# Mixture of experts: overflow tiles moved into the rounds of their experts, with weights addressed by a register

### Which function is being tuned?

```python
def hier_moe(h, w_rg, b_rg, w_re, b_re, w1e, w3e, w2e):     # h: 256 x 1024
    ...                                    # group by softmax, top 2 of its 8 experts
    for e in range(N_EXPERTS):             # 32
        he = jax.nn.silu(t @ w1e[e]) * (t @ w3e[e])          # 1024 -> 256
        out = out + cw[:, e:e + 1] * (he @ w2e[e])           # 256 -> 1024
```

### What does the change do?

There are still 12 rounds and 47 tiles. Rounds 0 and 1 hold four experts each. Each later round has a tile 0 (a further tile, of any expert) and two or three resident experts; five of the rounds with two have also a spare tile 3 at the end. The 15 further tiles are handed to the experts that overflow so that, where it can be, the tile lies in the round of its own expert; then TensorE reads its weights from the expert's slots at an address in a register, and the index of the load lies out of bounds. Otherwise the load goes to one of three fixed places, one for each part x, which is used again every round. The ring has 17 slots, and tile 0 has none of it.

```diff
-QUADS = N_EXP // 4
-MORE = 15
-ROUNDS = (0, 1, 2, 8, 3, 9, 4, 10, 5, 11, 6, 7)
-WSLOTS = 20
+EXPERTS = (4, 4, 2, 2, 2, 2, 2, 2, 3, 3, 3, 3)
+OWN = 2
+SPARE = (2, 3, 4, 5, 6)
+WSLOTS = 17
+def fixed(i):
+    if i < OWN:
+        return tuple(range(EXPERTS[i]))
+    return tuple(range(1, EXPERTS[i] + 1)) + ((3,) if i in SPARE else ())
 def tiles(i):
-    return (0, 1, 2, 3) if ROUNDS[i] != 11 else (0, 1, 2)
+    return fixed(i) if i < OWN else (0,) + fixed(i)
...
         def landed(i, x):
...
-            return sem, before + 16 * sum(4 for u in range(i % 3, i + 1, 3) if ROUNDS[u] < QUADS)
+            return sem, before + 16 * sum(EXPERTS[u] for u in range(i % 3, i + 1, 3))
+        def landed_again(i, x):
+            n = sum(1 for u, _ in further() if u <= i)
+            return (d_md, 16 * n) if x == 2 else (d_mgu, 32 * n)
...
         def weights(q, i, x):
             q.wait_ge(*landed(i, x))
-            return [place(loads.index((i, x, j))) for j in tiles(i)]
+            if i >= OWN:
+                q.wait_ge(*landed_again(i, x))
+            return {j: place(loads.index((i, x, j))) for j in fixed(i)}
+        def dynamic(pe, q, i):
+            n = 3 * (i - OWN)
+            q.wait_ge(v_mr, 9)
+            return [pe.value_load(spots_i[:, n + x:n + x + 1], min_val=0, max_val=BIGW - SLOT) for x in range(3)]
+        def moving(w, spot, x, j, c):
+            return BIG[:, bass.ds(spot[x] + c, 512)] if j not in w else w[j][:, c:c + 512]
...
             for i in range(1, NR):
-                pe_gate_up(pe, q, i, 0)
+                last, spot = spot, dynamic(pe, q, i) if i >= OWN else None
+                pe_gate_up(pe, q, i, 0, spot)
                 pe_turn_hidden(pe, q, i - 1)
-                pe_gate_up(pe, q, i, 1)
+                pe_gate_up(pe, q, i, 1, spot)
...
         def pool_experts(pool, q):
-            q.wait_ge(v_mr, 9)
-            for m, (i, x, j) in enumerate(loads):
-                k = 4 * (ROUNDS[i] - QUADS) + j
-                if k >= 0:
-                    place_free(q, m)
-                    pool.indirect_dma_start(place(m), ...)
+            q.wait_ge(v_mr, 10)
...
+            for i in range(OWN, NR + 1):
+                for x in (0, 1, 2):
+                    u = i - (x == 2)
+                    for k, (r, j) in enumerate(further()):
+                        if r != u:
+                            continue
+                        if j:
+                            m = loads.index((u, x, j))
+                            place_free(q, m)
+                            out = place(m)
+                        else:
+                            if u > OWN:
+                                q.wait_ge(*read(u - 1, x))
+                            out = BIG[:, again_at(x):again_at(x) + SLOT]
+                        pool.indirect_dma_start(out, ...)
```

More of the change, by code:

```diff
@@ L30, with expert, further @@
 SRING = 5
+BIGW = 55240
 N_EXP = 32
-QUADS = N_EXP // 4
-MORE = 15
-ROUNDS = (0, 1, 2, 8, 3, 9, 4, 10, 5, 11, 6, 7)
-NR = len(ROUNDS)
-WSLOTS = 20
-def tiles(i):
-    return (0, 1, 2, 3) if ROUNDS[i] != 11 else (0, 1, 2)
+EXPERTS = (4, 4, 2, 2, 2, 2, 2, 2, 3, 3, 3, 3)
+NR = len(EXPERTS)
+OWN = 2
+SPARE = (2, 3, 4, 5, 6)
+FAR = 4096
+WSLOTS = 17
[3 more added lines that the diff above has]
+    return tuple(range(1, EXPERTS[i] + 1)) + ((3,) if i in SPARE else ())
+def tiles(i):
+    return fixed(i) if i < OWN else (0,) + fixed(i)
+def expert(i, j):
+    if i in SPARE and j == 3:
+        return None
+    return sum(EXPERTS[:i]) + j - (i >= OWN)
+def further():
+    return [(i, j) for i in range(OWN, NR) for j in ((0, 3) if i in SPARE else (0,))]
 def expert_loads():
@@ L50, in expert_loads @@
             if i < NR:
-                o.extend([(i, x, j) for j in tiles(i)])
+                o.extend([(i, x, j) for j in fixed(i)])
         if i:
-            o.extend([(i - 1, 2, j) for j in tiles(i - 1)])
+            o.extend([(i - 1, 2, j) for j in fixed(i - 1)])
     return o
@@ L215, in build @@
         at = {order[i]: n for n, i in enumerate(split_slots)}
+        with ExitStack() as c2:
+            BIG = c2.enter_context(nc.sbuf_tensor("BIG", [P, BIGW], F32))
         EXTRA = sb("EXTRA", [P, SLOT])
@@ L248, in build @@
             WL = c2.enter_context(nc.sbuf_tensor("WL", [P, SRING, SLOT], F32R))
+        with ExitStack() as c2:
+            c2.enter_context(nc.sbuf_tensor("XGAP", [P, 8192], F32))
+            XWR = c2.enter_context(nc.sbuf_tensor("XWR", [P, 8, 128], F32))
         with ExitStack() as c2:
@@ L303, in build @@
         v_wk, a_wk, p_wk = signals("v_wk a_wk p_wk")
-        (v_ev,) = signals("v_ev")
+        v_ev, g_own = signals("v_ev g_own")
         p_mr, v_mr, a_mr, g_mr = signals("p_mr v_mr a_mr g_mr")
@@ L2545, in build @@
         ne, xe, oc, shf = [table(32) for _ in range(4)]
-        fv = table(16)
-        near, far = [table(4 * n).rearrange("p (s a r) -> p s a r", s=2, a=2) for n in (8, 4)]
+        fv = table(15)
+        near, far = [table(4 * n).rearrange("p (s a r) -> p s a r", s=2, a=2) for n in (NR, NR - OWN)]
         M = table(12)
-        wrow, wrow0 = [table(48).rearrange("p (k x) -> p k x", x=3) for _ in range(2)]
-        wrows = table(48).bitcast(U32)
-        col1, e32, kvec, idv, first = table(128), table(32), table(16), table(12), table(12)
+        wrow, wrow0 = [table(45).rearrange("p (k x) -> p k x", x=3) for _ in range(2)]
+        wrows = table(45).bitcast(U32)
+        col1, e32, kvec, idv, first = table(128), table(32), table(15), table(NR), table(NR)
+        first_far, turn_of, less32, lim, zc, half_, mid_, resid = table(NR - OWN), table(32), table(32), table(1), table(32), table(32), small[:, 160:192], small[:, 192:224]
+        gap = small[0:1, 224:296].rearrange("p (x e) -> p x e", x=3)
+        spots = small[0:1, 296:326].rearrange("p (x n) -> p x n", x=3)
+        spare_at = small[0:1, 326:329].unsqueeze(2)
+        rsum = small[:, 329:339]
+        spots_i = small[0:1, 96:126].bitcast(I32)
         warm3 = small[:, 491:492]
         EQ = RG[:, 0:512]
-        cmp = EQ.rearrange("p (k e) -> p k e", k=16)
+        cmp = EQ[:, 0:480].rearrange("p (k e) -> p k e", k=15)
         S12, C12 = RG[:, 512:1024], RG[:, 1024:1536]
@@ L2560, in build @@
         second = AR[:, 9216:9472].rearrange("p (a n) -> p a n", a=2)
-        XWR = AR[:, 8192:9216].rearrange("p (k s) -> p k s", k=8)
         HT = acc.rearrange("p b (c s) -> p b c s", c=2)
@@ L2571, in pool_tables @@
             pool.iota(col1, [[1, 128]], base=1, channel_multiplier=0, allow_small_or_imprecise_dtypes=True)
[L2572 to L2575, removed]
@@ L2576, in pool_tables @@
-            pool.iota(idv, [[128, 12]], base=1, channel_multiplier=1, allow_small_or_imprecise_dtypes=True).then_inc(*q.up(g_mr))
+            for out, pattern, base, cm in (
+                (e32[:, 0:8], [[32, 8]], 0, 0),
+                (e32[:, 8:20], [[128, 6], [32, 2]], 256 + 32, 0),
+                (e32[:, 20:32], [[128, 4], [32, 3]], 1024 + 32, 0),
+                (turn_of[:, 0:8], [[0, 8]], -1, 0),
+                (turn_of[:, 8:20], [[2, 6], [0, 2]], 0, 0),
+                (turn_of[:, 20:32], [[1, 4], [0, 3]], 11, 0),
+                (less32, [[1, 32]], -32, 0),
+                (kvec, [[1, 15]], 0, 0),
+                (first, [[128, NR]], 0, 0),
+                (first_far[:, 0:6], [[64, 6]], FAR, 0),
+                (first_far[:, 6:10], [[32, 4]], FAR + 32 * 11, 0),
+                (wrow0, [[0, 15], [128, 3]], 128 * row0 + 384 * 32, 1),
+                (idv, [[128, NR]], 1, 1),
+            ):
+                pool.iota(out, pattern, base=base, channel_multiplier=cm, allow_small_or_imprecise_dtypes=True).then_inc(*q.up(g_own))
@@ new lines, in pool_tables @@
+            q.own()
+            pool.iota(idv[0:32, 2:8], [[64, 6]], base=FAR + 1, channel_multiplier=1, allow_small_or_imprecise_dtypes=True).then_inc(*q.up(g_own))
+            pool.iota(idv[0:32, 8:12], [[32, 4]], base=FAR + 32 * 11 + 1, channel_multiplier=1, allow_small_or_imprecise_dtypes=True).then_inc(*q.up(g_own))
+            pool.iota(idv[96:128, 2:7], [[64, 5]], base=FAR + 32 + 1, channel_multiplier=1, allow_small_or_imprecise_dtypes=True).then_inc(*q.up(g_own))
+            for i in range(OWN, NR):
+                for j in fixed(i):
+                    e = expert(i, j)
+                    if e is not None:
+                        for x in range(3):
+                            pool.memset(gap[:, x, e - 8:e - 7], float(place_at(loads.index((i, x, j))) - again_at(x)))
@@ L2578, in build @@
+            for x in range(3):
+                ins = pool.memset(spare_at[:, x, :], float(again_at(x)))
+            ins.then_inc(*q.up(g_mr))
         shift2 = MOD[:, 24:32]
@@ L2718, in dve_routing @@
             for s in range(2):
-                ins = v.tensor_tensor(near[:, s], st8[:, 4 + s, :].unsqueeze(2).broadcast_to([P, 2, 8]), first[:, 0:8].unsqueeze(1).broadcast_to([P, 2, 8]), ALU.subtract)
```

(141 more changed lines are left out.)

### Where does the old version spend its time?

One profiled execution on the slowest core, in us unless ns is written; L12 is line 12 of the kernel. 1 busy time (PEld: TensorE's weight loads), 2 busy tenths in 40 slices (PEclk: granted clock), 3 DMA queues, 4 the chain that ended last, 5 costly groups with the idle time before them and its releaser, 6 DMA issues.

```text
span 1574.7 us, 30184 instructions
## 1 busy us (share of the span) xinstructions
PE 1503.6 (95%) x12726; PEld 1340.5 (85%) x12726; DVE 1054.4 (67%) x2072; ACT 728.6 (46%) x1537; POOL 52.5 (3%) x67
## 2 busy tenths in 40 slices
PE   7999999999999999999989999999999999689996
PEld 7999987889999999999779999989988987245543
DVE  7677775787877778777877777766888564122332
ACT  7454464555544555445465544454644233111213
POOL 0000001000000000000000000000000000233300
PEclk9999999999999999999999999999999999889998
DMA  9746652043756556664504566535420059998994
GB/s 357 290 150 271 259 204 108 27 180 115 298 225 248 234 195 246 244 273 180 214 13 176 201 252 272 225 134 215 161 81 29 2 230 421 419 414 323 413 419 193
DMA packets 54566, 350.82 MB, mean 223 GB/s; under 512 B 11168, under 2 KB 11424, under 8 KB 12704
## 3 DMA queue, kind: packets, MB, share of 16 engines
q1 hardware_dynamic: 47376, 340.73, 54.4%
q0 software_dynamic: 6480, 6.31, 1.2%
q10 hardware_dynamic: 576, 1.86, 0.3%
HBM read 388.71 MB, written 1.05 MB: 248 GB/s over the span
## 4 chain that ended last, share of the span: by engine, by line
PE 82%; DMA 7%; DVE 6%; ACT 3%; issue 1%; SPq 0%; POOL 0%; ACTq 0%; DVEq 0%; POOLq 0%
PE ps L425 21%; PE ps L427 21%; PE ps L426 21%; DMA AR<-in_w 4%; PE ps L2895 3%; PE ps L2924 2%; DMA EXTRA<-in_w 2%; PE ps L2872 1%; DMA AR<-in_w,RG 1%; PE ps L2107 1%; PE ps L1178 1%; ACT SQ L1112 1%; PE ps L2936 1%; DVE WL L412 1%; DVE HL L630 1%
## 5 line engine op out<-in xcount | busy, mean ns | idle before, releaser
L425 PE MATMUL ps<-HH,WH 128*128 128x256 f32 x1696 | 480.1, 283 | 17.1 <-DVE WL L412 11.5
L412 DVE TENSOR_TENSOR WL<-ring,WH 128x512 fp32r<-128x512 f32 x728 | 451.0, 685 | 49.1 <-ACT WH L401 41.6
L427 PE MATMUL ps<-HH,WL 128*128 128x256 f32 x1696 | 479.7, 283 | 0.0
L426 PE MATMUL ps<-HL,WH 128*128 128x256 f32 x1696 | 479.2, 283 | 0.0
L401 ACT ACTIVATE WH<-ring 128x512 fp32r<-128x512 f32 x728 | 395.2, 621 | 85.1 <-PE ps L427 66.6
L425 PEld LDWEIGHTS ps<-HH,WH 128*128 128x128 f32 x1696 | 320.9, 189 | 20.1 <-DVE HL L630 14.5
L427 PEld LDWEIGHTS ps<-HH,WL 128*128 128x128 f32 x1696 | 320.3, 189 | 0.0
L426 PEld LDWEIGHTS ps<-HL,WH 128*128 128x128 f32 x1696 | 319.9, 189 | 0.1
L427 PE MATMUL ps<-AH,WL 128*128 128x256 f32 x704 | 198.7, 282 | 0.0
L426 PE MATMUL ps<-AL,WH 128*128 128x256 f32 x704 | 198.5, 282 | 0.0
L425 PE MATMUL ps<-AH,WH 128*128 128x256 f32 x704 | 198.3, 282 | 0.2 <-DVE AL L802 0.2
(11 more groups left out here) (541 smaller groups left out, 2201.2 us busy)
## 6 DMA issues: line engine op xcount, KB each, us to landing
ring<-in_w SPq DMA_DIRECT2D x241, 1024.0 KB, 6.8
AR<-in_w SPq DMA_DIRECT2D x68, 1024.0 KB, 18.0
EXTRA<-in_w SPq DMA_DIRECT2D x5, 1024.0 KB, 18.2
SQ<-in_w SPq DMA_DIRECT2D x4, 1024.0 KB, 21.6
cols<-in_s SPq DMA_DIRECT2D x1, 2994.0 KB, 12.9
SQ<-in_w SPq DMA_DIRECT2D x4, 512.0 KB, 6.4
cons<-in_k ACTq DMA_DIRECT2D x1, 1634.0 KB, 9.7
XT<-in_x SPq DMA_DIRECT2D x2, 512.0 KB, 5.3
```

The source lines that it names most:

```text
L412: ins = v.tensor_tensor(lo(n)[:, s], ring[:, i % RING, s], hi(n)[:, s].bitcast(F32), ALU.subtract)
L425: pe.matmul(out, ah, bh, start=start, stop=False, skip_group_check=skip)
L426: pe.matmul(out, ah, bl, start=False, stop=False, skip_group_check=skip)
L427: return pe.matmul(out, al, bh, start=False, stop=stop, skip_group_check=skip)
```

### What were the times without the change?

| | |
|---|---|
| median of three runs | 1581.69 us (1579.05 to 1584.88) |
| profiled execution, its own time | 1576.52 us |
| its span in the trace | 1574.7 us |
| PE, DVE, ACT, POOL busy | 1503.6, 1054.4, 728.6, 52.5 us |
| expert stage (from the first expert load issued to the last down product's start) | 1281.56 to 1552.9 us |
| rate of the transfers in most of it | about 420 GB/s |
| moved by the software queue (the indirect loads) | 6.31 MB |
| indirect loads | 45, of 986 ns at least on GpSimd |

### Did it help?

The edit saved 0.65% of the run time.

The changed kernel takes 1571.97 us (median of 10 runs), the kernel before 1581.92 us beside it: a ratio of 0.9935, with a 95% interval of 0.9908 to 0.9963. That is faster by 0.65%, about 10 us. The profiled execution took 1567.86 us, its span is 1566.1 us.

What follows compares the result with a forecast made beforehand. Weight transfers bound the old expert stage; in the changed one, waits for indirect loads would start the last down product at about 1562 us against 1552.9, 9 us later: 1590 us, range 1565 to 1613.

Steps and rivals of the forecast that it cites:

- six transfers of 1 MB that are no longer made: Expert stage: six overflow transfers, 6.31 MB, 15 us at 420 GB/s; perhaps three quarters have a resident expert, saving 11 us.
- the end of the transfers: Expert stage, if nothing else bound: 8 us and 11 us saved, 19 us less, 1563 us.
- the new chain: From round 2, gate/up products wait for indirect loads, even empty; 11 to 12 us against 9.4 us of TensorE work.
- The step that failed: Nine steps, round 2 to round 11: 20 to 20.5 us each, from near 1356 us to 1536 to 1540.
- the tail: After round 11 starts: 13 us to down 10's end, 1.3 of issue, at least 7.3 of landing before down 11.
- The old hole: One 17 us round before the change: TensorE busy, DMA share 0.56, about 8 us lost; the change removes it.
- The register loads and addresses: TensorE's register loads and register addresses in each round: another 1 us a round, mostly under the wait.
- The strongest way to the other side: Less full queue: empty transfers land in 7.3 us, period near 17.5 us, down 11 starts near 1538, time 1567 us.

### Why was the prediction wrong?

The forecast was 1590 us, slower by half a per cent. Measured was 1571.97 us, faster by 0.65%. The time lies in the range, but not for the reasons of the sum; the direction is missed.

**The main cause of the gain: six transfers of 1 MB that are no longer made.** The queue of indirect loads moves 0.03 MB where it moved 6.31. With these loads put back alone the changed kernel took 1583.92 us, 12 us more and no faster than before; with them left out alone (their tiles then compute with whatever lies in the slots) the old kernel gained 21 us. The forecast had this mechanism, but took only three quarters of the tiles to find their expert in the round, 11 us; it was all of them, 15.0 us at 420 GB/s, and the old kernel's last down product came 16.7 us earlier without them. The 1590 us did not use this term at all: they follow the chain of waits below, which was put later than the end of the transfers.

**Where the rest of the gain went: the new chain, forecast rightly and costed wrongly.** The mechanism was that a gate/up product waits for indirect loads, even empty ones, and that the load for the second half can only be issued when the second half of the round before has been read. It is real: with a semaphore of its own for each half the changed kernel took 1559.34 us, 12.6 us less. In single traces, the starts of the last down product split the 8.8 us of the traces: from 1552.88 to 1536.17 us by the bytes (16.7 us), to 1534.63 us by all the rest of the change where this wait is taken away (1.5 us), and back to 1544.10 us by the wait (9.5 us). The executions of the old kernel alone spread over 12 us, so each part is known to some us only; the changed kernel's trace also entered the stage 1.6 us earlier than the other three, which makes the wait rather 11 us, nearer to the 12.6 of the times.

**The step that failed** is the price put on each round: "an indirect load needs 1 to 2.6 us of issue and 9.4 us to land ... 11 to 12 us", and so 20 to 20.5 us for all nine steps from round 2 to round 11, 180 to 184.5 us. They took 173.0 us, and no step took 20. Together with the tail this is the miss. The upper end of the sum is 1356 + 184.5 + 13 + 8.6 = 1562 us for the start of the last down product (the lower end, 1558, would have given 1586 us); the trace has 1354.56 + 173.0 + 13.3 + 3.2 = 1544.1. Of the 18 us, 11.5 lie in the nine steps, 5.4 in the tail and 1.4 in the start.

- The four steps into rounds 3 to 6 took 21.7 us in the mean, more than forecast. These rounds have a spare tile and so two loads for each part. From the end of the product to the next product it is 12.5 us (1363.55 to 1376.06) where TensorE has 9.4 us of work: 0.8 us until the first issue, 1.3 for the first, 10.2 for the second with its landing, and 0.2 until the product. In three of the four the clock adds to it: after an idle of 4.09 us the product that follows takes 5.34 us instead of 3.64, and the granted clock of 1399.1 to 1402.5 us is 0.61, between the two levels of 1.2 and 2.4 GHz. The three products take 4.5 us more than 3.64 each; without that the four steps would have taken an estimated 20.5 us in the mean, the upper end of the forecast, which had no clock in it.
- The five steps after that took 17.3 us. With one load it is 0.8 + 8.7 = 9.5 us, hidden but for some tenths. With the loads of the spare tiles left out, the early rounds too went to 17.2 to 17.4 us and the kernel to 1554.17 us, 0.9841 of the old one. One median for every round hid that the case with one load lies at the edge and the case with two beyond it.

Behind this lies how the empty loads follow one another. Beside full queues they land 2.6 us apart when they are issued 1.3 us apart: the four of the changed kernel's round 2, issued from 1338.52 to 1342.67 us, landed 8.1, 9.2, 10.5 and 11.7 us after their issue, and a single one of the late rounds 7.3 to 8.7 us after it. The forecast's 9.4 us was the median over groups of up to four. It also counted a load's issue beside its landing, which the trace counts from the start of the issue; that is 1 us too much, and about as much was left out at both ends of the wait (0.8 and 0.2 us).

**The tail** was forecast with at least 7.3 us of landing for the last empty load, the least seen before. It landed in 2.10 us: it was issued at 1541.67 us, the last static load landed at 1541.70, and nothing stood in its way. From the end of the down product before to the last one it was 3.2 us instead of 8.6. The old trace tells the landing of 15 of its 45 indirect loads, all of them issued beside full queues, so its minimum was no bound. The Trainium skill, "DMA: Bandwidth & Descriptors", section "Anatomy of one DMA — SWDGE (gpsimd) path", gives such a transfer a fixed cost of about 2.0 us and adds the bytes: here the trace agrees for the load to idle engines, 2.10 us, and not beside full queues, where a load without bytes took 8.6 us in the median.

**The old hole** (8 us) did go, but the pauses that the late rounds cause give 9 us back, which the forecast left out. With the wait for both halves taken away they vanish as well. A pause of some 2 us at 1320 us is new and stays; its cause isn't shown. The estimates add up: 15.0 us of bytes and 7.7 of the old hole, less 9.0 and 2.3 of new pauses, are 11.4 us; the last static load landed 11.0 us earlier, 9.4 when counted from the start of the stage.

**The register loads and addresses** of TensorE were put at 1 us a round. The rounds that wait for nothing take 17.2 us where they took 16.95: 0.25 us, most of it idle time of 0.16 to 0.33 us before the first half, and a product that follows on another takes 3.57 us as before.

**The strongest way to the other side** in the forecast, a period near 17.5 us and 1567 us in the end, is near what happened in five of the nine steps, though not for its reason: the queue was as full, but those rounds have one load for each part and not two.

Open stays why empty loads land 2.6 us apart beside full queues, when they move no weights.

### What carries over to other kernels?

When a transfer-bound stage drops bytes, count on the bytes at the measured rate, then look for every wait that the new way of serving them adds: one semaphore for two loads makes the first consumer wait for the later one, and here that took back more than half of the gain. Price such a chain for each kind of round, against the work that hides it, since a difference of 2 us decides whether it costs nothing or 4 us a round. An empty indirect load isn't free: beside full queues it took 7.3 us or more to land when it was alone, and one issued right behind another landed some 2.6 us after that one, so a wait should count the loads ahead of it.

### What did the runs show of the hardware?

- An indirect load whose indices are all out of bounds still makes its packets (6480 for 45 loads, 864 for 6) and, beside full static queues, lands 8.6 us after issue in the median and 13.8 at most; at the end of the stage, when the last static loads have landed or are just landing, it lands in 2.1 to 3.0 us.
- Such loads issued 1.3 us apart beside full queues land 2.6 us apart: 8.1, 9.2, 10.5 and 11.7 us after their issue in the changed kernel, 8.3 to 13.1 us for five in a row with the loads of the later rounds left out.
- From 1370 to 1520 us, in the three kernels that don't pause there, the transfers run at 420 GB/s with no empty load in the stretch (6 in all, before it), at 415 with 30 in all and at 413 with 45: the empty loads cost up to 1.7% of the rate.
- Reading a moving operand at an address in a register costs TensorE nothing that the trace shows: 3.57 us for 32 products that follow on others, with or without it.
- The clock after a short idle of TensorE isn't told by its length alone: in the changed kernel 3.48 us of idle time before round 6 were followed by 32 products in 3.64 us, and the same 3.48 us before round 2 by 32 products in 5.00; 3.12 us by 3.64, 3.39 and 4.09 us by 5.07 and 5.34. At a fall the granted clock of the stretch was 0.61.
